# Chunk sums in one PSUM bank, K products one round later, and the second block's gates and merged sums kept token-major

## The chip, the cores and the metric

The kernel runs on all 8 cores of one Trainium2 chip, in two dies of four cores. Each core has its own copy of the program and computes 128 of the 1024 tokens; the cores do not talk to each other. The metric is the device time of the slowest core, in microseconds (us). Each core has five engines that run side by side and wait for each other on semaphores: TensorE (PE), VectorE (DVE), ScalarE (ACT), GpSimd (POOL) and SyncE (SP), which here only issues DMA transfers.

## The reference, cut to what matters

A first transformer block (sliding-window attention beside an S5 state-space branch, then an MLP) is followed by a second block:

```python
def s5_ssm(u, ...):                     # first block, per group of 16 channels
    bu = einsum(u, b_bar)               # states from the inputs
    h = scan(a, bu)                     # complex diagonal recurrence over all tokens
    return einsum(h, c) + d_skip * u

def _hybrid_layer(x, norm_g, w_in, ...):         # second block
    h = _rmsnorm(x, norm_g)
    p = h @ w_in
    (u, v, z_a, x_b, b_g, c_g, z_b, x_c, z_c,
     g_a, g_b, g_c) = jnp.split(p, _split_points(), axis=-1)
    y_a = (_gmlp_branch(u, v, ln_g, ln_b, w_s, b_s) * jax.nn.silu(z_a)) @ w_pa
    y_b = (_shortconv_branch(x_b, b_g, c_g, conv_w, conv_b) * jax.nn.silu(z_b)) @ w_pb
    y_c = (_pool_branch(x_c, w_pool, pool_scale) * jax.nn.silu(z_c)) @ w_pc
    merged = (jax.nn.sigmoid(g_a) * y_a + jax.nn.sigmoid(g_b) * y_b
              + jax.nn.sigmoid(g_c) * y_c)
    return x + merged @ w_o
```

The model width is 1024, each branch is 512 wide, and the three gates `g_a`, `g_b`, `g_c` are 1024 wide each. All inputs are fp32. A last RMS norm ends the reference.

## The kernel before, in words

**Layout.** Activations lie feature-major: 128 features on the partitions, the core's 128 own tokens (144 with a halo of 16) along the free axis. A projection is made by `wide` (L551): for each of two output tiles of 128 features it runs `kb` fp32 matmuls with a 128x128 block of the weights as the stationary operand and 128 or 144 tokens as the moving one. In the trace one fp32 matmul has two records of PE.

**Weights.** They are packed on the host into panels of 128 partitions x 2048 fp32 (1 MiB, 16 blocks of 128x128). `raw` holds six panels, a ring (`SLOT`, `PREVIOUS`). SP's `panel(p)` (L459) waits until the panel that had the slot before has been used by PE (`tile_done` reaching `PANEL_END`), and issues the load. SP is one queue: panels come in the order of `PANEL_RUNS`.

**Order of the work.** `WORK` (L72 on) lists PE's groups by hand, each with its PSUM banks. A small program hands the eight banks of 512 fp32 out in a ring, and `begin(key)` on PE waits until the group that had the bank before was evicted.

**First stage (chunks of the state-space input, L602 to L634).** The tokens are taken in eight strided chunks of 128. `u_part(t)` makes 24 matmuls of 128x512 in fp32r: each fp32 operand is split into a high part rounded to fp32r and the rest (high x high, low x high, high x low). ACT makes the squares of a chunk (`x_square`) and the high parts (`x_high`), DVE sums the squares over the eight feature tiles (`x_sum`, L1191, into `sqs`, two buffers) and makes the low parts (`x_low`). `x_sums(t)` on PE (L602) is one tiny product with ones, into a bank of its own for each chunk. `SUMS_AFTER` puts the sums of chunks 0 and 1 behind chunk 0, and those of 2 and 3 behind chunk 1. DVE's `x_mean` (L1208) reads each sum on its own. ACT squares the key window (`SQN`) in its round for the last chunk, and PE uses it behind chunk 5.

**Attention rounds.** For u = 0 to 3 PE turns probabilities (`turned`), makes a gate projection (`gates`) and weights V (`weighted`). Behind round 1 it makes the K products of the state-space branch (`kernels`, L733, tile `kt`), which wait for `fx_ready` of DVE (L1313). ACT copies them to `Kt` (L1033), DVE adds the skip term (L1334) in its scan and SP then spreads `Kt` into `Lm`. The products `y` (L760) wait for `Lm` and for DVE's states (L1362). After them come gate 7, the turns of `z` and the products `gl` that read `SG`.

**Second block.** PE runs cx, bx, v2 (L823: 128x512 fp32, tokens stationary), cz, bc, pw (L839), sg (L846), bb, bz, au, az, then twelve groups of gates (`ga`, `gb`, `gc`, four each, 16 matmuls a group, from `xh2`), then the twelve branch products `cp`, `bp`, `ap` (8 matmuls a group). ACT makes the sigmoid of each gate group into `GT` (L1109), DVE multiplies and sums into `M` (L1499 to L1506). The output product `w3` adds x by eight products with the identity (L859), then runs 48 matmuls of 128x512 in fp32r (L872 to L876): ACT makes the high part of each half panel (`w_high`, L1142, tile `WH`), DVE the low part (`w_low`, L1483, tile `WL`), each in four buffers of 128x1024, and the same split is made of `M` (`MH`, `ML`). Here the tokens are the stationary operand, so the output is token-major. The last norm follows.

## Time and profile before

| | us |
|---|---|
| median of 3 runs (lowest, highest) | 497.24 (496.22, 499.97) |
| the profiled execution, its own time | 496.7 |
| span of its slowest core, first to last instruction | 494.5 |
| spans of all cores, 0 to 7 | 494.1, 492.6, 493.2, 494.5, 490.7, 494.4, 492.6, 492.8 |
| PE busy on the slowest core (core 3) | 467.9 |

The profile is one execution. Its time is 2.2 us more than the span, which is what lies around the first and the last instruction. All times in views are from the start of a core's span, and of core 3 unless another is named. "Idle before" in brackets is how long the engine sat idle before the group, and what ended that. PEclk is the clock that TensorE was granted, as a share of 2.4 GHz; it has two levels, 1.2 and 2.4 GHz (0.5 and 1.0).

### The profile page before, as it was taken

The page shows a single profiled execution, that of the slowest core. Times are in us where ns is not written, and L with a number is a line of the kernel's source. Part 1 is how long each engine was busy: PE and PEld are TensorE (multiplying, and loading weights), DVE is VectorE, ACT ScalarE, POOL GpSimd, SP SyncE. Part 2 cuts the span into 40 slices and gives each one's busy share as a digit, 9 for nine tenths or more (in the row PEclk, how much of TensorE's full clock was granted, in tenths as well). Part 3 has the DMA queues.
Part 4 walks back from the last instruction along what each step waited for, and adds up shares of the span by engine and source line. Part 5 has one row for each costly group of instructions (what it writes and reads, how often), then busy time and mean ns, then how long its engine had stood idle before and what let it go on. Part 6 is the DMA issues. An engine that isn't in the chain of part 4 may idle for free.

```text
span 494.5 us, 9932 instructions; the slowest of 8 cores (490.7 to 494.5 us)
## 1 busy us (share of the span) xinstructions
PE 467.9 (95%) x3698; PEld 442.2 (89%) x3698; DVE 207.9 (42%) x310; ACT 135.3 (27%) x265; POOL 121.3 (25%) x174
## 2 busy tenths in 40 slices
PE   1899999997999999999999999998999999999995
PEld 0678898996899899899999999997969999999994
DVE  4856998989994120632222000006354210000384
ACT  4745221885372303210110011102021013010322
POOL 2558998879970100010000000000000000000000
PEclk9999999999999899999999999999999999999999
DMA  7986148204389897257789977773687989898821
GB/s 217 284 267 207 37 129 299 85 2 171 107 77 335 250 311 259 87 185 280 275 232 327 348 260 260 276 258 133 210 299 266 331 293 311 262 357 285 312 99 44
DMA packets 24705, 111.62 MB, mean 226 GB/s; under 512 B 6507, under 2 KB 10452, under 8 KB 12500
## 3 DMA queue, kind: packets, MB, share of 16 engines
q1 hardware_dynamic: 23932, 110.34, 67.3%
q10 hardware_dynamic: 728, 0.65, 0.7%
q8 instruction: 32, 0.52, 0.4%
q14 instruction: 13, 0.11, 0.1%
HBM read 108.65 MB, written 1.15 MB: 222 GB/s over the span
## 4 chain that ended last, share of the span: by engine, by line
PE 79%; DVE 13%; issue 3%; DMA 2%; ACT 1%; DVEq 0%; SPq 0%; POOLq 0%; ACTq 0%
PE acc L558 46%; PE acc L803 13%; PE acc L616 3%; PE acc L622 3%; PE acc L619 3%; DMA raw<-in_panels 2%; PE acc L583 2%; PE acc L689 1%; PE acc L823 1%; DVE W L1330 1%; DVE tr L1329 1%; DVE W L1326 1%; PE acc L654 1%; DVE tr L1325 1%; PE acc L760 1%
## 5 line engine op out<-in xcount | busy, mean ns | idle before, releaser
L558 PEld LDWEIGHTS acc<-xh,raw 128*128 128x128 f32 x1280 | 149.7, 191 | 2.3 <-issue 2.3
L558 PE MATMUL acc<-xh,raw 128*128 128x128 f32 (+1 forms) x1280 | 150.7, 280 | 0.9 <-DVE xh L1402 0.9
L803 PE MATMUL acc<-HID,raw 128*128 128x144 f32 x512 | 63.2, 286 | 0.0
L803 PEld LDWEIGHTS acc<-HID,raw 128*128 128x128 f32 x512 | 62.9, 190 | 0.0
L558 PE MATMUL acc<-XN,raw 128*128 128x144 f32 x320 | 41.4, 290 | 0.5 <-DVE V L412 0.5
L558 PEld LDWEIGHTS acc<-XN,raw 128*128 128x128 f32 x320 | 40.3, 193 | 1.4 <-issue 1.3
L1172 DVE RECIPROCAL RM<-MS 128x144 f32<-128x144 f32 x2 | 2.1, 1053 | 82.6 <-ACT MS L895 82.6
L616 PE MATMUL acc<-WUH,XPH 128*128 128x512 f32 x64 | 19.7, 428 | 11.0 <-ACT WUH L921 11.0
L1533 POOL TENSOR_TENSOR rstd<-rstd,half_neg 128x1 f32<-128x1 f32 x1 | 0.6, 564 | 119.9 <-DVE rstd L1515 119.9
L1533 POOL TENSOR_TENSOR lnr<-lnr,half_neg 128x1 f32<-128x1 f32 x1 | 0.6, 577 | 106.8 <-DVE lnr L1442 106.8
L616 PEld LDWEIGHTS acc<-WUH,XPH 128*128 128x128 f32 x64 | 12.4, 199 | 14.8 <-issue 12.6
L1075 ACT ACTIVATE SQ<-acc 128x288 f32<-128x288 f32 x8 | 3.3, 410 | 79.6 <-PE acc L803 58.8
L1414 DVE TENSOR_TENSOR R<-R,RH 128x288 f32<-128x288 f32 x16 | 7.3, 457 | 37.5 <-ACT R L1098 37.4
L1499 DVE TENSOR_TENSOR M<-acc,G2c 128x256 f32<-128x256 f32 x4 | 1.7, 424 | 47.7 <-PE acc L558 47.7
L1098 ACT ACTIVATE R<-acc 128x288 f32<-128x288 f32 x16 | 6.5, 409 | 51.9 <-PE acc L558 48.3
L619 PE MATMUL acc<-WUH,XPL 128*128 128x512 f32 x64 | 18.6, 416 | 0.0
L622 PE MATMUL acc<-WUL,XPH 128*128 128x512 f32 x64 | 18.2, 409 | 0.0
L558 PE MATMUL acc<-xg,raw 128*128 128x144 f32 x128 | 16.8, 288 | 1.5 <-DVE xg L1402 1.5
L558 PEld LDWEIGHTS acc<-xg,raw 128*128 128x128 f32 x128 | 16.0, 190 | 2.2 <-issue 2.2
L1191 DVE TENSOR_REDUCE sqs<-sq 128x128 f32<-128x1024 f32 x8 | 15.7, 1974 | 1.5 <-ACT sq L903 1.5
L558 PE MATMUL acc<-MG,raw 128*128 128x144 f32 x128 | 16.2, 286 | 0.0
L558 PEld LDWEIGHTS acc<-MG,raw 128*128 128x128 f32 x128 | 15.9, 190 | 0.0
(336 smaller groups left out, 741.9 us busy)
## 6 DMA issues: line engine op xcount, KB each, us to landing
raw<-in_panels SPq DMA_DIRECT2D x94, 1024.0 KB, 6.1
xp<-in_x_strided SPq DMA_DIRECT2D x8, 512.0 KB, 11.7
XN<-in_x_window SPq DMA_DIRECT2D x1, 1088.0 KB, 9.6
raw<-in_panels SPq DMA_DIRECT2D x2, 512.0 KB, 8.5
b_scr<-brow ACTq DMA_DIRECT2D x1, 612.0 KB
xres<-in_x_window SPq DMA_DIRECT2D x1, 576.0 KB, 5.1
wst<-in_w_s SPq DMA_DIRECT2D x1, 512.0 KB, 9.8
fin<-in_final_row SPq DMA_DIRECT2D x1, 512.0 KB, 8.9
```

Source lines behind the costliest of these rows:

```text
L558: last = mm(tiles(key, n)[:, j, :], panel(p)[:, at_ + j * kb + k, :], x(k), start=(k == 0), stop=(k == kb - 1))
L583: last = mm(psum(key)[:, 0:n], ones[:], sq_[:, k, 0:n], start=(k == 0), stop=(k == KD - 1))
L616: mm(dst, XPH[:, t % 2, KW * h + k, :], halves(h, WUH)[:, k, :], start=(h == 0 and k == 0), stop=False)
L619: mm(dst, XPL[:, t % 2, KW * h + k, :], halves(h, WUH)[:, k, :], start=False, stop=False)
L622: last = mm(dst, XPH[:, t % 2, KW * h + k, :], halves(h, WUL)[:, k, :], start=False, stop=(h == 1 and k == KW - 1))
L654: last = mm(psum(("s", u), 2)[0:QT_ROWS, o:o + SPAN], QT[hp, j, n * QT_ROWS:(n + 1) * QT_ROWS], KT[hp, n * QT_ROWS:n * QT_ROWS + SPAN], st ...
L689: last = mm(psum(("vt", 0))[:, n * P:(n + 1) * P], XN[:, k, t0:t0 + P], panel(p)[:, KD + k, :], start=(k == 0), stop=(k == KD - 1))
L760: last = mm(psum(("y", q))[32 * j:32 * j + OWNCH, o * P:(o + 1) * P], U[:, g, CH - OWNCH:CH] if n == 0 else H[:, g, :], x[:, g, :], start= ...
L803: last = mm(tiles(("fo", i), N1)[:, j, :], panel(p)[:, k, :], HID[:, BLOCKS * h + k, :], start=(h == 0 and k == 0), stop=(h == 1 and k == ...
L1098: A(R[i % 2][:], tiles(("fi", i), N1), ACT.Relu).then_inc(evicted[BANK["fi", i]], 1)
L1191: nc.vector.reduce_sum(sqs[:, t % 2, :], sq[:, t % 2].rearrange("p k h -> p h k"), AX.X).then_inc(x_summed, 1)
L1414: link(TT(R[i % 2][:], R[i % 2][:], over_k(RH[:], 2, N1), ALU.mult))
```

## The change

It has five parts.

1. Chunk sums: the sums of four chunks go into one PSUM bank (eight banks before, two after), `sqs` has four buffers and no wait on PE, the sum of chunk 1 moves behind chunk 1, and DVE reads four sums with one instruction. ACT squares the key window in round 5, not in the last round.
2. The K products (`kernels`) move from behind attention round 1 to behind round 2, on PE and on ACT.
3. Gates token-major: `X2H` and `X2L` are the fp32r split of the normed input (one ACT copy, one DVE subtraction). Each gate is two groups of 24 matmuls of 128x512 in fp32r, with the weights split by `w_high` and `w_low` half panel by half panel. There are now 16 split panels, not 4. A split panel's slot is free for SP once DVE has made its low parts (`w_lo`), not once PE is done. `GT` is token-major, and ACT's sigmoid takes 512 columns.
4. Branch products token-major: six groups of four fp32 matmuls of 128x512. DVE multiplies and sums in halves of 512 columns (`M`, `MM`). Since `w3` needs `M` feature-major, PE turns it with eight transposes (`mt`), one half ahead of x's identity products and one behind them; `MH` and `ML` are made from PSUM.
5. The load of panel `pw` is cut to the 512 columns that are used.

The order on the host of the panels `ga`, `gb`, `gc`, `cp`, `bp`, `ap` changes with 3 and 4; their number and sizes do not. The diff, cut to its core:

```diff
-SPLIT = [("w3", i) for i in range(4)]
+SPLIT = [(name, i) for name in ("ga", "gb", "gc", "w3") for i in range(4)]
-SUMS_AFTER = {0: (0, 1), 1: (2, 3), 2: (4,), 3: (5,), 4: (6,), 5: (7,)}
+SUMS_AFTER = {0: (0,), 1: (1, 2, 3), 2: (4,), 3: (5,), 4: (6,), 5: (7,)}
-        work(("ss", _s))
+        work(("ss", _s // 4) if _s % 4 == 0 else ("ss_more", _s), int(_s % 4 == 0))
-    if _u == 1:
+    if _u == 2:
         work(("kt", 0))
-for _n, _c in (("bb", 2), ("bz", 2), ("au", 2), ("az", 2), ("ga", 4), ("gb", 4), ("gc", 4)):
-    for _i in range(_c):
+for _n in ("bb", "bz", "au", "az"):
+    for _i in range(2):
         work((_n, _i), 1, (_n, _i))
+for _n in ("ga", "gb", "gc"):
+    for _i in range(2):
+        work((_n + "_part", _i), 0, (_n, 2 * _i))
+        work((_n, _i), 1, (_n, 2 * _i + 1))
 for _n in ("cp", "bp", "ap"):
-    for _i in range(4):
-        work((_n, _i), 1, *(((_n, _i // 2),) if _i % 2 else ()))
+    for _i in range(2):
+        work((_n, _i), 1, (_n, _i))
+for _i in range(2):
+    work(("mt", _i))
...
+                elif PREVIOUS[p] in SPLIT_NO:
+                    sp.wait_ge(w_lo, 2 * (SPLIT_NO[PREVIOUS[p]] + 1))
-                sp.dma_start(raw[:, SLOT[p], :], io["panels"][p]).then_inc(w_in[SLOT[p]], 16)
+                n = KW * P if p == PANEL["pw", 0] else PAN
+                sp.dma_start(raw[:, SLOT[p], 0:n], io["panels"][p][:, 0:n]).then_inc(w_in[SLOT[p]], 16)
...
+            def half_panel(dst, p, h, j, hi_of, lo_of, first, last_one, lo_wait=None):
+                s = half_slot(p, j)
+                pe.wait_ge(w_lo, 2 * SPLIT_NO[p] + j + 1)
+                hi, lo = (t[s][:].rearrange("p (b m) -> p b m", m=W4) for t in (WH, WL))
+                for k in range(2):
+                    x = hi_of[:, 4 * h + 2 * j + k, :]
+                    mm(dst, x, hi[:, k, :], start=first and k == 0, stop=False, skip_group_check=True)
+                    mm(dst, x, lo[:, k, :], start=False, stop=False, skip_group_check=True)
+                if lo_wait is not None:
+                    pe.wait_ge(lo_wait, 2 * h + j + 1)
+                for k in range(2):
+                    last = mm(dst, lo_of[:, 4 * h + 2 * j + k, :], hi[:, k, :], start=False, stop=last_one and k == 1,
+                              skip_group_check=True)
+                if j == 0:
+                    last.then_inc(w_half, 1)
+                return last
+            for name in ("ga", "gb", "gc"):
+                for n in range(2):
+                    begin((name, n))
+                    for h in range(2):
+                        for j in range(2):
+                            last = half_panel(psum((name, n)), PANEL[name, 2 * n + h], h, j, X2H, X2L, h == 0 and j == 0,
+                                              h == 1 and j == 1)
+                        end(last, (name + "_part", n) if h == 0 else (name, n))
             for n, v in (("c", PY), ("b", CV), ("a", UA)):
-                for i in range(4):
-                    wide((n + "p", i), PANEL[n + "p", i // 2], 8 * (i % 2), KW, OWN, rows(v, 0, OWN))
+                for m in range(2):
...
+                    for k in range(KW):
+                        last = mm(psum((n + "p", m)), v[:, k, :], panel(p, KW)[:, k, :], start=(k == 0), stop=(k == KW - 1))
+            merged_turned(0)
...
+            merged_turned(1)
...
             A(V2[:], psum(("v2", 0)), ACT.Gelu_apprx_tanh)
+            act.wait_ge(NORM["pre2"]["normed"], 2)
+            A(X2H[:], xh2[:, :, HALO:N1], ACT.Copy).then_inc(x2h_ready, 1)
...
+            for i in range(2):
+                evict(("au", i), UA[:, 2 * i:2 * i + 2, :], ACT.Gelu_apprx_tanh, OWN)
+                w_high(0, i)
+            for i in range(2):
+                evict(("az", i), ZA[:, 2 * i:2 * i + 2, :], ACT.Silu, OWN)
+                w_high(1, i)
+            for t in range(5):
+                w_high(2 * t + 2, 0)
+                w_high(2 * t + 2, 1)
+                w_high(2 * t + 3, 0)
+                gate_out(t)
+                w_high(2 * t + 3, 1)
+            gate_out(5)
...
+            TT(X2L[:], xh2[:, :, HALO:N1], X2H[:].bitcast(f32), ALU.subtract).then_inc(x2l_ready, 1)
...
+            w_low(0, 0)
+            w_low(0, 1)
+            TT(UA[:], UA[:], ZA[:], ALU.mult).then_inc(vec_ready["a"], 1)
+            for n in range(1, 12):
+                w_low(n, 0)
+                w_low(n, 1)
```

`w_high`, `w_low`, `half_slot` and `half_free` (a half buffer is free once PE has used it two panels before) are as they were, now over 16 panels. Between the two halves of branch a, DVE makes the low parts of the first `w3` panel, and it makes those of the second one around the low parts `ML`.

## Rows read from the trace of the kernel before

**Rows 1.** The page: the span and the busy line of its first part

```profile
span 494.5 us, 9932 instructions; the slowest of 8 cores (490.7 to 494.5 us)
...
PE 467.9 (95%) x3698; PEld 442.2 (89%) x3698; DVE 207.9 (42%) x310; ACT 135.3 (27%) x265; POOL 121.3 (25%) x174
```

**Rows 2.** Chain of waits, core 3: start us, us, engine and line, xrecords

```profile
359.14 6.87 PE acc L823 x16
...
382.91 93.10 PE acc L558 x832
...
477.80 0.23 PE acc L872
...
488.24 0.47 PE acc L876 x2
```

**Rows 3.** Timeline of PE, chunk stage: three rows of core 3, two of core 4

```profile
19.11 0.28 PE L602 MATMUL acc<-ones,sqs 128*128 128x2 f32 x2
...
21.02 0.35 PE L602 MATMUL acc<-ones,sqs 128*128 128x2 f32 x2 [1.63 <-DVE sqs L1191]
...
29.40 1.20 PE L616 MATMUL acc<-WUH,XPH 128*128 128x512 f32 x4
...
20.45 0.35 PE L602 MATMUL acc<-ones,sqs 128*128 128x2 f32 x2 [1.42 <-DVE sqs L1191]
...
27.23 1.20 PE L616 MATMUL acc<-WUH,XPH 128*128 128x512 f32 x4
```

**Rows 4.** Windows of PE, core 3, chunk stage: busy, PEclk, DMA share, GB/s

```profile
22.00:24.00 2.00, 2.00 (x7) 0.62 1.13 296
```

**Rows 5.** Timeline of PE, core 3: first K product and first y product

```profile
120.22 0.43 PE L733 MATMUL acc<-FXr,BBr 128*32 128x128 f32 x8 [2.58 <-DVE FXi L1313]
...
151.79 0.41 PE L760 MATMUL acc<-Lm,U 128*18 128x128 f32 x8 [0.66 <-DVE H L1362]
```

**Rows 6.** View of the tile raw, 380 to 495 us: halves of a panel split

```profile
L1142 ACT ACTIVATE WH<-raw x8: 1040/1044/1063, 463.8 to 483.4; 128x1024 fp32r<-128x1024 f32 x8
...
L1483 DVE TENSOR_TENSOR WL<-raw,WH x8: 1218/1218/1226, 470.2 to 484.8; 128x1024 fp32r<-128x1024 f32 x8
```

**Rows 7.** Windows, core 3, the gates: engines, PEclk, DMA share, GB/s

```profile
411.40:454.30 42.90, 42.90 (x386) 42.90 (x385) 0.69 (x1) 5.88 (x13) 0.00 (x0) 1.00 0.90 307
```

**Rows 8.** Timeline, core 3: the idle time where X2H and X2L are put

```profile
369.66 1.28 ACT L1109 ACT_TABLE_LOAD   x1 [1.68 <-PE acc L558]
...
377.19 0.46 DVE L1453 TENSOR_TENSOR BX<-acc,BX 128x288 f32<-128x288 f32 x1 [4.82 <-PE acc L558]
```

**Rows 9.** View of the tile raw, SP's loads issued 420 to 440 us

```profile
DMA to landing us min/median/max: 6.7/8.5/9.6
```

**Rows 10.** Chain of waits, core 3: 32 turns of U, one record each

```profile
89.04 3.49 PE acc L697 x32
```

**Rows 11.** Timeline of DVE, core 3: the sums of chunks 2 and 3

```profile
22.59 3.80 DVE L1191 TENSOR_REDUCE sqs<-sq 128x128 f32<-128x1024 f32 x2
```

**Rows 12.** Timeline of ACT and DVE, core 3: copies of K, addition into K

```profile
122.81 2.63 ACT L1033 ACTIVATE Kt<-acc 32x512 f32<-32x512 f32 x4 [4.67 <-PE acc L733]
...
131.52 1.05 DVE L1334 TENSOR_TENSOR Kt<-Kt,kd 32x256 f32<-32x256 f32 x1 [0.24 <-DVE W L1330]
```

**Rows 13.** PE timeline, y to SG: core 3, core 7 and its window, core 4

```profile
171.93 0.73 PE L558 MATMUL acc<-SG,raw 128*128 128x144 f32 x4 [0.53 <-DVE SG L1383]
...
149.78 0.41 PE L760 MATMUL acc<-Lm,U 128*18 128x128 f32 x8 [2.82 <-DVE H L1362]
...
169.91 0.73 PE L558 MATMUL acc<-SG,raw 128*128 128x144 f32 x4 [0.53 <-DVE SG L1383]
...
150.00:154.00 4.00, 4.00 (x96) 4.00 (x91) 0.27 (x1) 0.81 (x2) 0.00 (x0) 0.57 1.02 358
...
149.70 0.41 PE L760 MATMUL acc<-Lm,U 128*18 128x128 f32 x8 [0.83 <-DVE H L1362]
...
168.17 0.73 PE L558 MATMUL acc<-SG,raw 128*128 128x144 f32 x4 [0.53 <-DVE SG L1383]
```

More of the change, by code:

```diff
@@ L170 @@
     work(("w3", _i), 1, ("w3", 2 * _i + 1))
+SUM_KEY = {t: ("ss", t // 4) if t % 4 == 0 else ("ss_more", t) for t in range(TAU)}
 DONE, BANK, TURN, BEFORE, PANEL_END = {}, {}, {}, {}, {}
@@ L742, in _ @@
                 weighted(u)
-                if u == 1:
+                if u == 2:
                     kernels()
@@ L856, in _, with merged_turned @@
+            def merged_turned(m):
+                begin(("mt", m))
+                pe.wait_ge(m2_ready, m + 1)
+                for k in range(4):
+                    f = slice((4 * m + k) * P, (4 * m + k + 1) * P)
+                    last = nc.tensor.transpose(psum(("mt", m))[:, k * P:(k + 1) * P], M[:, f], ident[:])
+                end(last, ("mt", m))
+            merged_turned(0)
             for n in range(2):
@@ L1217, in _ @@
             x_sum(3)
-            for t in range(4):
-                x_mean(t)
+            x_means(0)
             x_low(3)
             x_sum(4)
-            x_mean(4)
             for t in range(4, TAU):
@@ L1578, in _ @@
             link(TT(T1, T1, T2, ALU.add))
-            for t in range(4):
-                freed(pool, ("ss", t))
+            freed(pool, ("ss", 0))
             rsqrt(ssb[:, 0:4], 4, rs_ready)
@@ L1631, in _ @@
                 more_powers(PWr, PWi, slice(n + 1, 2 * n + 1), slice(1, n + 1), slice(n, n + 1), n)
-            for t in range(4, TAU):
-                freed(pool, ("ss", t))
+            freed(pool, ("ss", 1))
             rsqrt(ssb[:, 4:8], 4, rs_ready)
@@ L1754, in panels, with halves @@
     pool = np.concatenate([pool, np.zeros((P, PAN - KW * P), np.float32)], axis=1)[None]
+    def halves(w):
+        return np.concatenate([whole_rows(w[:, n * W4:(n + 1) * W4]) for n in range(2)], axis=0)
     def second(c, n=512):
```

156 lines of the change are left out of this document (78 added, 78 removed).

## The prediction

> **What bounds the kernel now.** I read the page first, then the chain of waits, then PE's idle times on several cores. On the slowest core PE is busy for 467.9 of 494.5 us [rows 1]. So TensorE sets the pace nearly everywhere, and an edit is worth what it takes from PE, or from the few waits in PE's way.
>
> In the second block the chain of waits is one unbroken piece of PE from 382.91 us: 832 records in 93.10 us, 0.1119 us a record, 0.2238 us for an fp32 matmul of 128 columns (two records) [rows 2]. By the code it holds 8 groups from bb to az (256 records, 28.6 us), the 12 gate groups (384 records, 43.0 us) and the 12 branch groups (192 records, 21.5 us). The output product is PE's as well: from 477.80 to 488.71 us, 48 fp32r matmuls of 512 columns, 0.2273 us each, 1.36 us for the six of a half panel [rows 2].
>
> In the chunk stage PE does stop. On core 3 the sum of chunk 0 is made at 19.11, then PE waits 1.63 us for DVE's sum of chunk 1, and chunk 2 begins at 29.40 [rows 3]. On core 4 the same wait is 1.42 us, but chunk 2 begins at 27.23 [rows 3]. Most of the 2.2 us between them is the clock: core 3 was granted 0.62 of it, on average, from 22 to 24 us, right behind that wait [rows 4]. The slowest core decides, so core 3's path counts.
>
> In the attention rounds PE waits 2.58 us for DVE at the K products, and 0.66 us for DVE at y [rows 5]. Everything between hangs on DVE's scan, not on PE: PE arrives at y early.
>
> **The change, part by part.** The sum is made against the profiled execution's own 496.7 us (span 494.5 and 2.2 around it). The median of the runs is 497.24, 0.5 more.
>
> *Gates.* 192 fp32 matmuls at 0.2238 are 43.0 us. 144 fp32r matmuls at 0.2273 are 32.7 us [rows 2]. On PE alone: -10.2 us. PE gets this only if the split keeps up. ACT makes a half panel in 1.044 us, DVE in 1.218 [rows 6]. For 24 halves that is 25 us on ACT (with six sigmoids of some 0.6 us, 29) and 29.2 on DVE, beside 32.7 on PE. DVE and ACT have room for it: in the gates DVE was busy 0.69 and ACT 5.88 of 42.9 us [rows 7]. With four half buffers, a buffer that PE leaves is filled again after 1.04 + 1.22 + some 0.2 for the handovers = 2.5 us, and PE wants it after three other halves, 4.1 us. One place is tighter: behind the first gate group ACT loads a table (1.28 us, as before CZ [rows 8]) and makes the sigmoid (0.6) before it splits: 1.28 + 0.6 + 1.04 + 1.22 + 0.2 = 4.3 against 4.1. I take 0.3 us for that and its echo (ends 0 and 1.3, a whole table load). Net -9.9.
>
> *Loads for the gates.* PE now takes 1 MiB in 2.72 us, 385 GB/s. In the gates before, the DMA engines were busy at a share of 0.90 for 307 GB/s [rows 7], so full they carry about 341 GB/s, 3.07 us a panel. Twelve panels then lag by 12 x 0.35 = 4.2 us. The ring pays for that: a load is issued six panels ahead (21.5 us before), lands 8.5 us later [rows 9], and the split wants it two panels (5.4 us) sooner than PE did, so 7.6 us are spare. Cost 0; ends 0 and 4.2. The Trainium skill, "DMA: Bandwidth & Descriptors", section "Where 436 GB/s comes from", speaks against this edit: for loads from HBM about 358 GB/s per core is the limit. By it, and without the ring's lead, the gates would take 12 x 2.93 = 35.1 us, and the whole kernel 2.4 us more than I forecast. The rows of this case come out a little under that limit, and show the lead that covers it.
>
> *Branch products.* 96 matmuls at 0.2238 are 21.5 us. The new form is in the trace as v2: 8 matmuls in 6.87 us, 0.859 each [rows 2]; 24 are 20.6. -0.9 us.
>
> *Turning M.* 8 transposes at 3.49 / 32 = 0.109 us [rows 10] are 0.9 us, all in PE's path. Does PE wait for M as well? Let T be the end of the last branch product. DVE makes two low halves (2.44) between the halves of branch a; product and sum of 512 columns are about 0.65 each (estimated from 1.218 for 1024 [rows 6]). So DVE finishes the first half at T - 2.1, its low halves at T + 0.4, and the second half at T + 1.8. PE turns the first half until T + 0.45 and adds x with eight products until T + 2.25, then turns the second half: no wait. The output product starts at T + 2.7, where it stood at T + 1.8. DVE's next low half and the first ML end at about T + 3.5, PE wants ML at T + 3.6. I allow 0.2 for that (ends 0 and 1.2, one low half late). +1.1 us.
>
> *X2H and X2L.* One ACT copy of 1024 columns (1.04) and one DVE subtraction (1.22). They fall where ACT sits idle 1.68 us and DVE 4.82 us [rows 8]. Cost 0; were the cover gone, up to 1.2. *Short panel pw*: 0.75 MiB less, 2.3 us of DMA time where no row shows PE waiting for a load: 0, ends 0 and 0.
>
> Second block: -9.9 - 0.9 + 1.1 = -9.7 us.
>
> *Chunk sums.* Chunk 1 no longer waits for its own sum: it starts at 19.3, and at full clock its 24 matmuls end at 24.8 (24 x 0.2273). But the sums of chunks 1 to 3 now stand behind it, and DVE ends the last of them at 22.59 + 3.80 = 26.39 [rows 11]; nothing in the edit makes DVE's sums sooner, as their queue was full already. So the wait is moved, not removed: 1.6 us at 24.8. Then come three sums and the bias row, 0.9 us, and chunk 2 at 27.3. That is 2.1 sooner than 29.40 on core 3, where the clock fell, and about nothing on core 4 (27.23). On the slowest core: -2.1 if the clock stays up, -0.4 if it falls at the new place (the 1.7 us that it costs, priced below). ACT's earlier square of the key window and the single read of four sums are hidden: PE is the late one.
>
> *K products.* PE loses its wait of 2.58 us. Gain on the path: none, since PE waits for DVE at y anyway [rows 5], now by some 4 us. What could be late is `Kt`. PE is free at 117.6; one round (16 matmuls of 144 columns, 4.0 us by the price above, and about 2 for turning and weighting) puts the K products at 123.6, until 126. ACT copies in 2.63 us, until 128.6; DVE adds at 131.52 [rows 12]. 2.9 us spare: cost 0, and every us beyond that would be a us. But the longer idle before y costs something. Core 7 waited 2.82 us at y; from 150 to 154 us its clock was 0.57, and it reached SG 20.13 us after y began. Core 4 waited 0.83 us and took 18.47. The price is 1.7 us [rows 13]. With 4 us of idle every core will pay most of it. Core 3 took 20.14 us there already (151.79 to 171.93 [rows 5, 13]), without that idle, so on it the loss may only change its place. The ends are 0 and 1.7; I take 0.9.
>
> First part of the kernel on the slowest core: -2.1 + 0.9 = -1.2 us.
>
> Sum: -9.7 - 1.2 = -10.9 us, 485.8 for the profiled execution, 486.3 for the median.
>
> **The rivals.**
>
> *R1, the idle time only moves.* Both waits of the first part come back as lost clock: the new wait of 1.6 us at 24.8 lowers the clock in chunk 2 (-0.4 is left of -2.1), and the idle before y costs 1.7 more. For it: waits of 1.63 and 2.82 us were each followed by the lower clock. Against: 1.42 was not, and chunk 1 keeps PE busy right up to the wait. First part +1.3, time 488.8.
>
> *R2, the loads bind in the gates.* For it: loads took up to 9.6 us to land in the middle of the gates [rows 9], at a lower demand, and the load of the last norm's gain falls there. Against: share 0.90, not 1. If the rate were 269 GB/s (3.9 us a panel), 12 x 1.18 = 14.1 us of lag less the 7.6 spare would cost 6.5: 492.8. At 307 GB/s it is 0.7: 487.0.
>
> *R3, slower than before: the split becomes the bound.* If ACT's and DVE's halves did not overlap (each waits for the other, or the half buffers come free too late), a half would take 1.04 + 1.22 = 2.26 us, 24 of them 54.3, against 43.0 before: +11.3 in the gates, +0.2 behind them, -1.2 in front: 507.5 against the median. It decides from 1.79 us a half (43.0 / 24). Against: each engine alone needs 1.04 or 1.22, and in the output product the same four buffers ran at 1.36 us a half with no gap in the chain [rows 2].
>
> **How the numbers follow.** Forecast 0.75; R1 0.13; R2 0.09; R3 0.03. The forecast's own range is 484.5 (clock up everywhere, no stall) to 488. Up to 490 it takes in R1 and the mild end of R2; below, 484. Range 484 to 490. What a measurement can tell from no change is about 1%, 5 us: faster by over 1% means under 492.3. That holds for the forecast, R1 and most of R2: 0.94. Within 1%: 0.03, slower by over 1%: 0.03.
>
> **What would show it.** The gates as one unbroken stretch of PE of 32.7 to 33.3 us with DVE near 29 us busy, DMA share near 1; PE's idle behind chunk 1, ended by DVE's sums, and chunk 2 at 27.3 on all cores; no idle at the K products, 4 us before y, with PEclk under 1 behind it; eight transposes and the output product 0.9 us later behind the last branch product. It is wrong if PE waits for WL inside the gates (R3), if ACT's WH waits for loads there (R2), if DVE waits for `Kt`, or if the first part gives nothing (R1).

## The result, and the profile after

The changed kernel took 514.35 us in the median of four executions (511.17 to 514.53), against 498.61 us for the kernel before, run in the same set (496.22 to 519.81). The ratio that the comparison gives is 1.0337, with a 95% interval of 1.029 to 1.0384. I had forecast 486.3 us, in a range of 484 to 490. The forecast was wrong, sign included.

The page of the changed kernel shows why before any stage is looked at. Its lines, to be read beside [rows 1]:

```profile
span 513.0 us, 9233 instructions; the slowest of 8 cores (509.0 to 513.0 us)
...
PE 484.6 (94%) x3322; PEld 439.1 (86%) x3322; DVE 236.5 (46%) x319; ACT 158.5 (31%) x284; POOL 120.3 (23%) x174
...
PEclk9999999999979888888888888999999999999998
```

PE issues 376 records fewer and is busy for 16.7 us more. That can't come from more work; the row PEclk says where it comes from: an 8 through a third of the span. Ahead of the prediction I wrote that PEclk has two levels, 0.5 and 1.0; the records of these runs hold a third one, 0.8125 (0.81 in the windows). The windows of core 4 put edges and numbers to it (columns as in [rows 7]: window, length, busy time and records of five engines, PEclk, DMA share, GB/s):

```profile
156.00:166.00 10.00, 10.00 (x115) 9.62 (x107) 3.20 (x5) 3.99 (x8) 0.00 (x0) 1.00 0.49 159
168.00:325.00 157.00, 156.50 (x1055) 155.64 (x1054) 29.37 (x62) 19.55 (x49) 5.60 (x5) 0.81 0.64 224
327.00:480.00 153.00, 149.36 (x1025) 131.89 (x1024) 60.64 (x97) 45.88 (x68) 0.58 (x1) 1.00 0.78 267
```

From about 167 to 326 us TensorE was granted 0.81 of its clock, in this execution on all eight cores. The code there (the branches' products, the MLP) is the same in both kernels. By the clocks listed for each core, one of the other three executions has the stretch on all eight cores too. In the other two it falls on some cores only, always on both of a pair (0 and 1, 2 and 3, and so on), and the other cores keep the full clock. A later run of the same kernel had both kinds in its profile. Its cores:

```profile
core 0: 487.4 us, clock 0.989
core 1: 483.3 us, clock 0.990
core 2: 511.9 us, clock 0.934
core 3: 511.7 us, clock 0.933
...
```

So there are two spans of a core to tell apart: 485 us or so at full clock, and some 24 us more with the stretch, and one pair with the stretch is enough for the slowest core. The kernel before has the same stretch in some executions, by its time also in the one of 519.81 us. The ratio of 1.0337 sets executions of the changed kernel with the stretch against executions of the kernel before without it. Like against like it turns round. In the two later sets in which the changed kernel itself ran again, all its 13 executions and 19 of the 22 of the kernel before had a pair at 0.81. The medians were 514.34 against 519.38 us, and 513.65 against 519.24 (0.990 and 0.989); in the second of the two the comparison, which takes the few executions of the kernel before that have no stretch, gives 1.0328 again. Cores at full clock had a mean span of 485.4 and 485.7 us in those sets, against 493.6 and 493.4 before: 8 us less.

The rest of the profile after, stage by stage. The chunk stage, timeline of PE, core 3 and then core 4, to be read beside [rows 3]:

```profile
25.98 0.35 PE L616 MATMUL acc<-ones,sqs 128*128 128x2 f32 x2 [1.29 <-DVE sqs L1253]
...
26.82 1.19 PE L631 MATMUL acc<-WUH,XPH 128*128 128x512 f32 x4
...
27.34 0.35 PE L616 MATMUL acc<-ones,sqs 128*128 128x2 f32 x2 [0.47 <-DVE sqs L1253]
...
28.17 1.20 PE L631 MATMUL acc<-WUH,XPH 128*128 128x512 f32 x4
```

The wait has moved behind chunk 1, is 0.3 us shorter on core 3 and 1.0 us on core 4 than it was, and chunk 2 begins 2.6 us sooner on core 3 and 0.9 us later on core 4. At y, the timeline and then the window of core 4:

```profile
150.80 0.63 PE L775 MATMUL acc<-Lm,U 128*18 128x128 f32 x8 [5.56 <-DVE H L1422]
```

```profile
150.00:155.00 5.00, 4.20 (x80) 3.93 (x84) 1.27 (x3) 0.46 (x1) 0.00 (x0) 0.50 0.98 308
```

The idle time at the K products has gone, the one ahead of y has grown from 0.83 us [rows 13] to 5.56 on this core, and y runs at half the clock (1.2 GHz): a group of 8 takes 0.63 us where it took 0.41. The gates, by the chain of waits of core 4 (start, us, what):

```profile
407.17 28.78 PE acc L570 x256
...
441.82 1.07 issue
...
443.39 1.06 ACT WH L1184
...
446.82 1.23 DVE WL L1540
448.11 15.59 DMA raw<-in_panels
463.84 1.07 ACT WH L1184
465.00 1.24 DVE WL L1540
...
472.29 20.60 PE acc L901 x48
```

What was one piece of PE in [rows 2] is now broken by DMA: for 15.59 us the chain runs through the landing of panels. PE's gates begin at 435.7 us and its branch products at 472.1, so the gates take 36.4 us on this core, where I had 33.0. The branch products take 20.60 us, where I had 20.6.

### The profile page after: what moved, and what is told of

Read it like the earlier page. It is cut to its first block, busy times and chain, and to the rows that moved or that the text cites. A ratio compares the mean times of both kernels' runs of the same rounds, so it can differ in the third digit from the quotient of the medians.

```text
span 513.0 us, 9233 instructions; the slowest of 8 cores (509.0 to 513.0 us)
## 1 busy us (share of the span) xinstructions
PE 484.6 (94%) x3322; PEld 439.1 (86%) x3322; DVE 236.5 (46%) x319; ACT 158.5 (31%) x284; POOL 120.3 (23%) x174
## 4 chain that ended last, share of the span: by engine, by line
PE 77%; DVE 11%; DMA 5%; issue 3%; ACT 2%; DVEq 0%; SPq 0%; POOLq 0%; ACTq 0%
PE acc L570 36%; PE acc L818 13%; DMA raw<-in_panels 5%; PE acc L901 4%; PE acc L631 2%; PE acc L634 2%; PE acc L637 2%; PE acc L595 2%; PE acc L879 1%; PE acc L704 1%; PE acc L874 1%; PE acc L875 1%; PE acc L838 1%; PE acc L578 1%; PE acc L735 1%
## 5 line engine op out<-in xcount | busy, mean ns | idle before, releaser
L570 PEld LDWEIGHTS acc<-xh,raw 128*128 128x128 f32 x896 | 119.6, 209 | 0.9 <-issue 0.9
L570 PE MATMUL acc<-xh,raw 128*128 128x144 f32 (+1 forms) x896 | 120.3, 303 | 0.1
L818 PE MATMUL acc<-HID,raw 128*128 128x144 f32 x512 | 69.7, 304 | 0.0
L818 PEld LDWEIGHTS acc<-HID,raw 128*128 128x128 f32 x512 | 69.4, 206 | 0.0
L1540 DVE TENSOR_TENSOR WL<-raw,WH 128x1024 fp32r<-128x1024 f32 x32 | 38.0, 1222 | 8.4 <-ACT WH L1184 7.6
L1184 ACT ACTIVATE WH<-raw 128x1024 fp32r<-128x1024 f32 x32 | 32.9, 1054 | 26.7 <-DMA raw<-in_panels 23.7
L874 PE MATMUL acc<-WH,X2H 128*128 128x512 f32 x48 | 19.5, 407 | 2.0 <-DVE WL L1540 2.0
L570 PE MATMUL acc<-MG,raw 128*128 128x144 f32 x128 | 19.4, 322 | 0.0
L570 PEld LDWEIGHTS acc<-MG,raw 128*128 128x128 f32 x128 | 19.1, 222 | 0.0
L875 PE MATMUL acc<-WL,X2H 128*128 128x512 f32 x48 | 18.8, 391 | 0.0
```

The costliest lines, as they stand in the source:

```text
L570: last = mm(tiles(key, n)[:, j, :], panel(p)[:, at_ + j * kb + k, :], x(k), start=(k == 0), stop=(k == kb - 1))
L818: last = mm(tiles(("fo", i), N1)[:, j, :], panel(p)[:, k, :], HID[:, BLOCKS * h + k, :], start=(h == 0 and k == 0), stop=(h == 1 and k == ...
L874: mm(dst, x, hi[:, k, :], start=first and k == 0, stop=False, skip_group_check=True)
L875: mm(dst, x, lo[:, k, :], start=False, stop=False, skip_group_check=True)
L1184: A(WH[half_slot(p, j)][:], raw[:, SLOT[p], j * HALF:(j + 1) * HALF], ACT.Copy).then_inc(w_hi, 1)
L1540: TT(WL[s][:], raw[:, SLOT[p], j * HALF:(j + 1) * HALF], WH[s][:].bitcast(f32), ALU.subtract).then_inc(w_lo, 1)
```

## The experiments

In the expectations T1 to T5 are theories of the stretch at 0.81: T1, the longer idle time ahead of y brings it (T1', a new idle time would do the same); T2, the chunk sums do; T3, it comes by itself, whatever these edits do; T4, the second block's fp32r work does; T5, the places of the idle times set how often it comes. G1 and G2 are theories of the gates: panels that land late, or the split's own chain. An execution without the stretch on any core is called free. I count pairs of cores at 0.81, four to an execution, from the mean clock that each execution lists for each core (about 0.94 or less with a stretch, 0.98 or more without). "Full-clock cores" are all the others of the same kernel; their mean span is what I compare. The runs were made in four sets, not all on the same chip, with the kernel before in each. Its full-clock cores had a mean span of 493.6, 493.6, 492.7 and 493.4 us in the four. So a difference of under 1 us between kernels of different sets shows little; where I compare across sets I say so.

**Undoing the parts.** First the K products back in round 1, all else changed:

```
-                if u == 2:
+                if u == 1:
                     kernels()
```

(and the same in ACT's reads and in the order of the banks)

> The changed kernel with one part undone: the K products and their copies are back behind attention round 1. In the changed kernel every core is granted 0.81 of the clock from about 167 to 326 us, and the cores' mean clock is 0.93. Theory T1 (the idle time of 4.5 to 5.6 us before y, then all cores starting again at once, brings the lower clock): the idle before y is under 3 us again, no stretch at 0.81, mean clock 0.98 to 0.99 on all cores, time 486 to 491. Rival T2 (the chunk sums do it) and rival T3 (it has to do with the chip in that hour and not with the kernel): this kernel is as slow as the changed one in most executions, 510 to 515, with clock 0.93.

Measured: 488.96, 509.87, 511.95 and 513.29 us; a pair at 0.81 in three of the four executions. Full-clock cores 484.85 us. Then the reverse, the K products in round 2 alone in the kernel before:

> The kernel before with one part done: only the K products and their copies are moved behind attention round 2. T1 (the move brings the lower clock): idle before y 4 us or more, a stretch of some 158 us at 0.81 behind it, mean clock 0.93, time 515 to 525. T2 (chunk sums) and the sum I predicted: full clock, 497 to 499, the loss of clock before y alone. T3 (chance): full clock in some executions and 0.81 in others, as in the kernel before.

Measured: 514.91 to 523.07 us, six of six executions with a pair at 0.81 (10 pairs of 24). Full-clock cores 494.1 us. Next the changed kernel with the chunk sums as before, K products in round 2:

```
-SUMS_AFTER = {0: (0,), 1: (1, 2, 3), 2: (4,), 3: (5,), 4: (6,), 5: (7,)}
+SUMS_AFTER = {0: (0, 1), 1: (2, 3), 2: (4,), 3: (5,), 4: (6,), 5: (7,)}
```

(and a bank and a read for each chunk, as before)

> The changed kernel with the chunk sums undone (sums of chunks 0 and 1 behind chunk 0, a bank for each, two buffers), the K products left behind round 2. T1: the idle before y stays, so the lower clock does too, 510 to 516. T2: clock 0.99, 487 to 492. T3: a mixture of both.

Measured: 514.25 to 515.91 us in five executions, 491.3 in the sixth; 6 pairs of 24; full-clock cores 486.5 us. Last of this set, both first-stage edits undone, so the second block and the short panel alone:

> The changed kernel with both parts of the first stage undone: chunk sums and K products as before, the second block's gates, branch products, turned sums and short panel as changed. T1 and T2: clock 0.99, and the second block's gain alone: my sum said -9.7, of which loads that came late in the gates took some 3.5, so 488 to 492. T3: 510 to 515 in a part of the executions. A rival T4 (the second block's own fp32r work brings the lower clock, though it comes later than where the clock fell): 510 to 515 in all.

Measured: 491.01 us once, 510.75 to 514.97 in four; 5 pairs of 20, one of them with a lowered clock for a shorter time only (mean clock 0.97 and 0.96, spans 491.2 and 494.3 us); full-clock cores 485.5 us. The kernel before in this set: 497.23, 497.68 and 499.81 us, and four executions at 520.54 to 521.22.

What follows. Every kernel has the stretch, with or without each part, so no part is its sole cause: T2 and T4 fall in that form. And the cores that it leaves alone give the price of each part, clean of it: second block and short panel 493.6 to 485.5, -8.1 us; chunk sums 485.5 to 484.85, -0.7. For the K products the kernel without the move and the changed kernel stand in different sets. From 484.85 to 485.7 it is +0.8; by each one's distance to the kernel before (8.7 us against 8.2 and 7.7) it is +0.5 to +1.0; in the kernel before alone, within one set, it is +0.6.

**The idle time ahead of y.** 40 matmuls on operands that are there fill it:

```
+            begin(("y", 0))
+            for i in range(40):
+                mm(psum(("y", 0))[:, 0:N1], ident[:], AO[:, i % KW, 0:N1], start=True, stop=True)
             pe.wait_ge(l_in, 16 * 2 * TAU)
```

> Leaves nothing of the change out. TensorE, which stands idle for 4.5 to 5.6 us ahead of y once the K products run in round 2, is given 40 matmuls of the shape of its neighbours (128x144, 127 ns each, 5.1 us) on operands that are there, into the bank that y writes first. T1 (the idle time ahead of y brings first the half clock at 148 to 155 us and, from 167 us, the stretch at 0.81): the granted clock shows no half ahead of or in y, y's 16 groups take 3.4 us instead of 5.6, and at least 4 of 6 executions have no pair of cores at 0.81, so a slowest core near 488 and a time near 489. T3 (the 0.81 stretch comes by itself, whatever the idle time): the half clock at y may go, but most executions still have a pair at 0.81 and lie at 510 to 515 us, as those of the changed kernel.

> The changed kernel itself, on the same chip as the run with fillers ahead of y. T1 and T3 both: 510 to 515 us wherever a pair of cores is granted 0.81, 487 to 490 us without. T1: hardly an execution without such a pair (at most 1 in 6), clearly fewer than with the fillers. T3: about as many as with the fillers.

> The kernel before with the same 40 matmuls (5.1 us) ahead of y, where TensorE stands idle for only 0.8 us on one core and up to 2.8 us on others, so y starts 2.3 to 4.3 us later on each core and the undisturbed cores' spans grow by about that, from 493 to 496 or 497 us. T1: no half clock at y, and no pair at 0.81 in at least 5 of 6 executions, time near 500. T3: 0.81 stretches as often as in the kernel before, about every second execution, those at 522 to 526 us.

The last of these is the same edit in the kernel before. With the fillers the changed kernel took 493.14 and 493.44 us in two free executions, and 515.98 to 518.16 in four others; 6 pairs of 24. The changed kernel beside it: 513.59 to 514.76 us, none of seven free, 19 pairs of 28. The kernel before with fillers: three of six free (505.72 to 507.08), 5 pairs of 24; the kernel before: one of eleven free, 16 pairs of 44, with one execution at 575.19 us. My price for the fillers was wrong: an fp32 matmul is two records, and I had counted one. They took 9.96 us, so y began 4.6 us later on core 4 and full-clock cores rose from 485.4 to 488.7 (in the kernel before from 493.6 to 502.5). The first half of T1 held: the half clock at y is gone on all eight cores. The second did not. Windows of core 0 of the kernel with the fillers:

```profile
100.00:114.00 14.00, 14.00 (x122) 13.21 (x121) 12.70 (x19) 12.55 (x35) 10.19 (x10) 1.00 0.16 46
118.00:160.00 42.00, 42.00 (x326) 39.80 (x326) 31.33 (x29) 14.08 (x19) 26.84 (x17) 0.81 0.75 174
165.00:270.00 105.00, 104.50 (x794) 103.12 (x787) 26.15 (x53) 20.49 (x47) 4.50 (x4) 0.81 0.57 187
280.00:450.00 170.00, 168.01 (x1315) 160.57 (x1315) 46.53 (x91) 34.60 (x62) 1.68 (x2) 1.00 0.83 267
```

Here the clock goes to 0.81 near 116 us, ahead of y and of any half clock, with PE busy all the time. The changed kernel itself, run beside it, has the same on four of its cores (0, 1, 4 and 5, from 114.4 to 115.1 us). Core 5:

```profile
80.00:113.00 33.00, 32.91 (x284) 31.13 (x283) 29.82 (x48) 25.57 (x70) 25.97 (x45) 1.00 0.26 89
116.00:150.00 34.00, 34.00 (x273) 31.79 (x272) 31.11 (x28) 14.16 (x19) 27.09 (x17) 0.81 0.64 135
```

On these four cores PE has no idle time ahead of y at all, as the slower work fills it, and their spans are 501.5 to 505.3 us: 16 to 20 us above the full-clock cores, not 24. Idle time ahead of y is no condition for the stretch.

Whether it changes the odds is another question, since pairs of one execution are not independent. So I took whole executions as the unit: those of two kernels are dealt out to the two at random, again and again, and I count how often the difference in pairs comes out at least as large as the measured one. With the changed kernel's 19 pairs in 7 executions against 6 in 6 with the fillers, that is 0.6% of the deals. In the kernel before, 16 in 11 against 5 in 6, it is 17%. On the odds, one more pair of runs was to tell. PE waits in round 1 for the same results as when the K products stood there, the products staying in round 2, with the changed kernel beside it.

```
+                if u == 1:
+                    pe.wait_ge(fx_ready, 1)
+                    pe.wait_ge(kd_ready, 4)
                 if u == 2:
                     kernels()
```

> The changed kernel, its K products still in round 2, but TensorE waits in round 1 for the same results of VectorE and ScalarE as when they ran there: the idle time of 2.6 to 3.3 us at 116 to 120 us is back, and the one ahead of y shrinks from 5.5 to about 2.3 us. T1 and T5 (the place of the idle times sets how often a pair of cores is put to 0.81): the odds fall from 2 in 3 of the pairs to those of the kernel before, about 1 in 3. T3 (the placing has nothing to do with it): as many pairs as in the changed kernel itself, run in the same set. Full-clock cores at 485 to 486 us for both.

> The changed kernel itself as the control of this set. T1 and T5: about 2 of 3 pairs at 0.81 and hardly an execution without one. T3: no more pairs than the kernel before and the other kernels of the set. Whatever the theory: executions with a stretch at 510 to 515 us, and the kernel before beside it, where it has one, at 517 to 522 us, so like against like the change is 5 to 7 us faster.

The pause was there (timeline of PE, core 4):

```profile
118.80 1.19 PE L680 MATMUL acc<-ident,prob 72*128 72x72 f32 x8 [3.37 <-DVE FXi L1376]
```

With it: 489.35 to 513.89 us, one of eight free, 7 pairs of 32, full-clock cores 485.0 us. The changed kernel: 509.1 to 514.28 us, none of six free, 10 pairs of 24, 485.7 us. The kernel before: two of eleven free, 11 pairs of 44. Dealt out as above, 7 of 32 against 10 of 24 comes by chance in 1.2% of the deals. With the fillers' 0.6% that speaks for T5 and against T3 in what they say of the odds. But it is two comparisons on one chip, and the fillers in the kernel before show little, so T5 is likely and not shown.

**The gates.** The load of the final gain (512 KB) stood in SP's queue ahead of the third gate's panels. It goes behind the last panel (with the K products in round 1):

```
             for p in range(PANEL["gc", 0], NPAN):
                 panel(p)
+            sp.wait_ge(NORM["mlp"]["x"], 2)
+            sp.dma_start(fin[:].rearrange("p h m -> p (h m)"), bass.AP(io["final_row"].tensor, 0, [[0, P], [1, D]])).then_inc(fin_in, 16)
```

> The changed kernel with the K products back in round 1 (its full-clock cores had a mean span of 484.8 us), and the load of the final gain (512 KB, issued in the middle of the gates) put behind the last panel. G1 (the gates are 3.5 us longer than worked out because their panels land late): 512 KB at the 330 to 345 GB/s of that stretch is 1.5 us, so the gates become 1 to 1.5 us shorter on the cores where ScalarE's split waits for a panel, and the mean span of full-clock cores is near 483.6. G2 (the split's own chain on ScalarE and VectorE sets the gates' pace): no change, 484.8. Neither speaks of the 0.81 stretches.

Full-clock cores 483.8 us, 1.1 below the 484.85 of the kernel with the K products in round 1. That one ran in another set, in which the kernel before stood 0.9 us higher, so the spans alone do not show the gain; the gates in the traces do, below. One execution free (487.1 us), the others 509.13 to 511.29; 9 pairs of 24. Of the changed kernel's gates the view of the tile raw, core 4, 435 to 475 us, says which idle time stood ahead of the engines that use it:

```profile
its engine sat idle before it (us, times) until:
  ACT WH L1184: 7.3, 9
  DMA raw<-in_panels: 6.3, 5
  issue: 1.4, 6
...
DMA to landing us min/median/max: 8.1/15.0/17.3
```

The same view with the load moved (408 to 448 us):

```profile
its engine sat idle before it (us, times) until:
  issue: 3.8, 16
  ACT WH L1184: 3.5, 4
  PE acc L879: 2.1, 7
...
DMA to landing us min/median/max: 6.4/10.0/13.2
```

No engine waits for a panel any more, and a load lands in 10.0 us in the median where it took 15.0. I measure the gates from the start of PE's first weight load in them to that of the first branch product. They took 33.4 to 36.2 us over the eight cores of the changed kernel (34.6 in the mean), 33.2 to 35.2 (34.3) with only the K products back in round 1, and 33.2 on each of the eight with the load moved as well. That is 1.1 us in the mean for the one 512 KB load. G1 it is, and this load was all of it. Next, each gate's eviction behind both halves of a split:

```
                 w_high(2 * t + 3, 0)
-                gate_out(t)
                 w_high(2 * t + 3, 1)
+                gate_out(t)
```

> As the kernel before it, and each eviction of a gate (0.60 us, the first with a table load of 1.28 us) comes behind both halves of the next panel's split instead of between them. G2: the stall of 0.71 us of TensorE behind the first table load goes, and the mean span of full-clock cores falls by 0.5 to 0.9 us against the kernel before it. G1: the stall moves to where a panel is late, below 0.3 us gained.

488.49 us free, seven executions at 506.52 to 511.11, 12 pairs of 32. Full-clock cores 483.5 us, -0.3; the gates 32.9 to 33.0 us, -0.3. PE and its weight loads (PEld) behind the first table load, core 4, load moved, then PEld at the same place with this edit too:

```profile
417.75 0.47 PE L874 MATMUL acc<-WH,X2H 128*128 128x512 f32 x1 [0.32 <-DVE WL L1540]
...
417.72 0.19 PEld L874 LDWEIGHTS acc<-WH,X2H 128*128 128x128 f32 x1 [0.71 <-issue]
...
419.19 0.19 PEld L874 LDWEIGHTS acc<-WH,X2H 128*128 128x128 f32 x1 [0.44 <-issue]
```

The 0.71 us that I had called a stall of TensorE is the idle time of its weight loads. The matmuls themselves stood for 0.32 us, and with the edit they no longer stand there. So the size is G1's, and less than G2 asked. The last run on the gates leaves out half of the load of eight panels, so only its times mean something:

> Of the 8 panels of the second and third gate only the first half is loaded, so the second half of each is what the slot held before; nothing else is left out (with the K products in round 1 and the final gain's load last). That takes 4 MB of 12.5 from the stretch of the gates. G1 (late panels make the gates 36.5 us instead of 33.0): the gates become 33.0 to 33.5 us, ScalarE's split waits for no panel, and full-clock cores lie at 481 to 482. G2 (the split's own chain does): they stay above 35 us.

The gates took 33.2 us on each core, as with whole loads. So once the gain's load is away, the panels cost nothing. Full-clock cores were at 484.3 us, not at the 481 to 482 that I had written: I had counted a gain that the moved load had already given. In each of the three executions two pairs were at 0.81 (509.55 to 512.44 us).

**Work in the place of the idle time.** The last two attention products go from behind z to ahead of y, and DVE's reads of them with them:

```
             attention_branch(0)
             attention_branch(1)
+            attention_branch(2)
+            attention_branch(3)
```

> The changed kernel with the last two attention products (4.2 us of TensorE) moved from behind z to ahead of y, into its idle time of 4.5 to 5.6 us; nothing is left out. Behind z TensorE then waits for Zg for about 2.7 us where it worked for 4.2. So full-clock cores: 485.5 - 1.5, near 484.0. T1 (the idle time ahead of y makes the 0.81 stretch likelier): pairs of cores at 0.81 fall from 31 of 44 to about 1 in 4, as with the fillers. T3 (no link): 2 of 3 pairs as in the changed kernel. A new idle time of 2.7 us at gl could take the place of the old one (T1'): then the half clock shows at 165 us and the odds stay.

Two executions free (493.86 and 493.94 us), five at 507.09 to 508.88, one at 563.08; 8 pairs of 32. Full-clock cores 489.2 us, 3.5 more than the changed kernel's 485.7 in another set (4.2 to 4.7 more by the distance to the kernel before), not 1.5 less. The timeline of PE, core 0, tells why:

```profile
151.46 5.83 PE L570 MATMUL acc<-AO,raw 128*128 128x144 f32 x32 [5.13 <-DMA raw<-in_panels]
157.22 0.41 PE L777 MATMUL acc<-Lm,U 128*18 128x128 f32 x8
...
169.06 5.68 PE L570 MATMUL acc<-Zg,raw 128*128 128x144 f32 x32 [1.95 <-ACT Zg L1109]
```

The products' panel wasn't there. In SP's queue it stands behind 16 copies that wait for the kernel K, and PE waited for it until 151.5 us. So the idle time was kept and y pushed to 157 (154 to 158 us over the eight cores). All three edits together, with that flaw:

> The changed kernel with all three edits: the last two attention products ahead of y, the final gain's load behind the last panel, gates' evictions behind both halves of a split. If all three add: full-clock cores at 485.5 - 1.5 - 1.2 - 0.7 = 482.1, a free execution near 485 to 486. T1: a pair at 0.81 in about 1 of 4; T3: in 2 of 3, and then 508 to 511 us.

506.89 to 508.18 us and one execution at 542.25, none free, 9 pairs of 24; full-clock cores 488.1 us, 1.1 below the kernel with the attention products alone. So load and order gave 1.1 of the 1.9 us that I had added up. Last, the panel is loaded ahead of those copies:

```
-            for p in range(5, PANEL["at", 0] + 1):
+            for p in range(5, PANEL["at", 1] + 1):
                 panel(p)
             shift_kernels(sp, 0, TAU)
```

(the loop behind the copies begins one panel later)

> The changed kernel with the last two attention products ahead of y, the final gain's load behind the last panel and gates' evictions behind both halves of a split, as before, and now the products' panel is loaded ahead of the 16 shifted copies of the kernel K, behind which it landed at 151 us. If that late panel was why those products gained nothing (they waited 5.1 us for it and y ran at 155 to 157 us), y is back at 151 us, and full-clock cores lie at 488.1 - 5 to 6, near 482.5, below every kernel so far; a free execution near 485 us. If the products themselves or the new wait at gl cost it, the cores stay near 488. T1: pairs at 0.81 as rare as in the kernel before.

Measured: 485.69 to 505.96 us, median 486.25. The ratio to the kernel before, of executions without the stretch, is 0.978, with a 95% interval of 0.9751 to 0.9808: clearly faster, while a gain of a full 2% lies at the edge of the interval. Full-clock cores 482.9 us. Four of six executions had no pair at 0.81, and 2 pairs of 24 did. Its timeline of PE, core 4:

```profile
141.18 8.00 PE L570 MATMUL acc<-AO,raw 128*128 128x144 f32 x64
150.82 0.41 PE L777 MATMUL acc<-Lm,U 128*18 128x128 f32 x8 [1.65 <-DVE H L1422]
...
163.26 6.25 PE L570 MATMUL acc<-Zg,raw 128*128 128x144 f32 x32 [1.95 <-ACT Zg L1109]
```

The 64 records stand in the idle time, y is back at 150.8 at full clock, and the half clock has moved to Zg (0.57 in the window from 160 to 168 us). It is the fastest kernel of the study: 10.4 us below the kernel before on full-clock cores, and 2.7 below the changed kernel, both of the same set. The kernel with the same three edits and the late panel differs from it in the place of that panel alone, and its distance to the kernel before, in its own set, was 4.6 us.

## Why the prediction was wrong

The step that failed is the base of the sum, 496.7 us for the profiled execution and 497.24 for the median, to which every term was added. I took it that the execution whose rows I read shows the clock that the kernel gets. I took durations at full clock from one execution ([rows 2] and [rows 13] among them), and the rivals knew only of the drop to half the clock behind an idle time. That TensorE may be granted 0.81 for 160 us in which it never stops was in no rival. It is worth more than the whole change. The three executions that I predicted from were without it, and nothing in a profile at full clock tells of it; the fourth of the same kernel took 519.81 us.

Its price is seen within one execution, the one whose cores are shown above. The windows of core 0 (first row) and of core 2 (the other two), then, on core 0 and on core 2, the start of the MLP's last group on each:

```profile
168.00:325.00 157.00, 154.78 (x1252) 153.48 (x1251) 29.93 (x62) 22.58 (x59) 5.83 (x5) 1.00 0.79 267
...
168.00:325.00 157.00, 156.50 (x1055) 155.64 (x1054) 30.06 (x62) 19.59 (x49) 5.60 (x5) 0.81 0.72 226
329.00:480.00 151.00, 148.50 (x1015) 131.07 (x1014) 60.65 (x97) 45.31 (x65) 0.58 (x1) 1.00 0.87 268
```

```profile
318.47 15.84 PE L818 MATMUL acc<-HID,raw 128*128 128x144 f32 x128
...
343.06 15.84 PE L818 MATMUL acc<-HID,raw 128*128 128x144 f32 x128
```

In the same 157 us core 0 does 1252 records and core 2 1055; at the last group core 2 is 24.6 us behind, and its span is 24.5 us longer. Both began y at nearly the same time, 150.5 and 150.8 us, behind nearly the same idle time of 5.54 and 5.56 us, so the kernel's own order doesn't decide between them.

On this the Trainium skill has a rule, in "TensorE: Matmul & The Clock Gate", Part 1, section "Seeing it yourself": on the default power profile, when three cores of a die run dense matmuls, a limit on the peak current takes the whole die to 13/16 of the clock, 1.95 GHz, and holds it while the load lasts; it advises to budget sustained dense matmuls on all cores with that clock. The level agrees with the 0.8125 of these records. Two things don't. Cores 2 and 3 had the stretch while 0 and 1 of the same die did not. And it ended at 327 us on core 2, behind which PE was busy for 148.5 of 151 us at a clock of 1.00. Closest to the rule as a whole comes one execution of the kernel before, of 575.19 us: its cores 6 and 7 had a mean clock of 0.814 over their whole spans and cores 4 and 5 of 0.84, while 0 to 3 had 0.99; no trace of it was kept. By that rule taken whole, kernel before and kernel after would both be slowed throughout, which no set of runs shows. What it offers a forecast is the level, as a rival with a chance of its own. Had I known that about 1 pair in 3 has it (27 of 88 pairs of the kernel before in the two sets that hold the changed kernel too, at least one pair in 19 of 22 executions), I would have given 486 us without and some 24 us more with the stretch, the second as the likelier, and the range could not have ended at 490.

The terms themselves came out as follows. They were forecast for the slowest core of one execution, and are measured here as differences of the means over full-clock cores.

- *Second block, forecast -9.7.* Measured -8.1. The gates' -9.9 was mis-sized: the loads were put at 0 with ends at 0 and 4.2, and cost 0.2 to 3.0 us by core in the profile after (1.4 in the mean), and 1.1 in the mean with the K products in round 1. So the mild side of R2 came true, and its cause was the small thing that R2 only mentioned, the gain's load in the middle of the gates. The ring's lead did cover the twelve panels: with the load moved no core waits. But the 7.6 us of spare were too many, as 512 KB at 341 GB/s are another 1.5 us, and 4.2 + 1.5 would still have been covered. A likely reason, which no run tests: the 21.5 us of lead were six panels at the old pace, and at 2.72 us a panel six are 16.3. The stall behind the table load was put at 0.3, and PE stood there for 0.32 on every core; moving the eviction gave 0.3 back. What the DMA engines carry was as estimated (341 GB/s at a share of 1): 344 GB/s at a share of 1.00 in the window from 455 to 465 us.
- *Branch products, forecast 20.6 us.* 20.60 on core 4.
- *Turning M, forecast +1.1, the output product 2.7 us behind the last branch product.* It began at 495.58 on core 4, 2.7 us behind 492.9; the first low half was 0.18 us late, where 0.2 was allowed.
- *Chunk sums, forecast -2.1 on the slowest core.* The wait came where it was expected (1.29 us at 25.98 on core 3, 1.6 forecast), and chunk 2 at 26.8 on core 3, 27.3 forecast. But the gain is core 3's. Core 4 lost 0.9, cores 0 and 5 have the half clock there (for 3.4 us, from 27.7 and 27.4 us on), and the mean gives -0.7. A place that costs only where the clock falls is worth less than the slowest core of one execution shows.
- *K products, forecast +0.9.* Measured +0.5 to +1.0. The idle time ahead of y was to be 4 us and was 4.5 to 5.6, and all eight cores paid the half clock. `Kt` was in time: the kernel K was whole at 131.7 us on core 4, and on core 3 before at 132.6 [rows 12].
- *R3.* The split never was the bound: DVE 26.57 and ACT 25.23 us busy in the 36.6 us from 435.7 to 472.3 us on core 4.

In sum -8.1 - 0.7 + 0.8 = -8.0 us of the -10.9 forecast; measured directly, within a set, it is -8.2 and -7.7. An execution of the changed kernel with all cores at full clock did not occur in 17; its full-clock cores reached 488.3 us at most, which would be a time near 490, at the very end of my range.

## What stays open

What starts the stretch, and why it lasts as long as it does. In the profiles it began at 114 to 117 us or at 164 to 171 us, nowhere else, and lasted 158 to 161 us from either. It can be longer: three executions without a kept trace took 575.19, 563.08 and 542.25 us, with mean clocks down to 0.81 on a pair where one stretch of 160 us gives 0.93.

The change does make it likelier, by the two sets that hold both kernels. The changed kernel had 19 pairs in 7 executions against 16 in 11, then 10 in 6 against 11 in 11. Dealt out as above, within each set, that comes by chance in 0.03% of the deals. Both sets ran on the same chip, so for others it is not shown. (Over everything: 41 of 68 pairs and none of 17 executions free, against 51 of 160 pairs and 7 of 40 free.) Why is open. Kernels that share the K products in round 2 with it had from 2 of 24 to 10 of 24. Filling the idle time, giving the pause back, and the last kernel (6 of 24, 7 of 32, 2 of 24) all came out lower than the changed kernel beside them. Something in the order of the first 170 us matters for the odds, it seems; which step, these runs don't tell.

## What to carry to other kernels

Before forecasting a change of 2% for a kernel on all cores, look at the granted clock of each core in every execution, not at one profile: a stretch at 0.81 may be worth more than the change, and one pair of cores sets the time. Compare edits on the spans of cores at full clock, within one set of runs, and for effects under 1 us on the stage's own length in the traces. A stage that is to eat its loads faster is to be freed of every other load in the same queue first, and work moved into an idle time needs its operands' place in that queue moved with it. Here 512 KB cost 1.1 us in the mean and up to 3, and a panel behind 16 waiting copies turned a gain into a loss of about 4 us.

## What the runs showed of the hardware

A granted clock of 0.8125 for 158 to 161 us on pairs of cores, in some executions, with TensorE as busy ahead of it as behind it. It cost a core some 24 us where it began near 167 us, and 16 to 20 where it began near 115 us. Which pairs varied from one execution to the next; within a pair the starts lay at most 0.4 us apart (core 2 at 167.8 and core 3 at 167.6 us in the run above). It doesn't need the half clock right ahead of it, and the half clock can fall into it. Each idle time of 4.5 us or more ahead of y came with half the clock (1.2 GHz) for 3.4 to 6.8 us, from within that idle time or from the first products of y on.
